# A ninth weight slot, work moved off the first expert, an earlier activation table, and thinner gate products, in a transformer block on one core

**Trace summary.** The page is one execution under the profiler, slowest core; times in us unless marked ns, Lnnn a source line. Parts: engine busy times, 40 slices in busy tenths (PEclk is TensorE's granted clock), DMA queues, the critical chain, the costliest instruction groups (busy, mean ns, idle before and its releaser), DMA issues.

```text
span 1406.3 us, 21550 instructions
## 1 busy us (share of the span) xinstructions
PE 1306.5 (93%) x9049; PEld 707.6 (50%) x9049; DVE 358.8 (26%) x866; ACT 310.0 (22%) x507; POOL 29.5 (2%) x62
## 2 busy tenths in 40 slices
PE   7999998999999899999899989999999999988997
PEld 6887777788779534333333333333333343333332
DVE  3337854422335412111211111111211121111211
ACT  2130122332111122212321132112211222112221
POOL 4000100000010000000000000000000000000000
PEclk9999999999999999999999999999999999999999
DMA  8634341111208789999999999999999999999996
GB/s 284 194 125 150 95 145 60 61 62 62 92 31 325 312 364 423 427 427 426 427 428 427 428 428 428 429 428 429 427 429 427 428 429 428 428 427 428 428 428 264
DMA packets 71503, 453.28 MB, mean 322 GB/s; under 512 B 4168, under 2 KB 43164, under 8 KB 46876
## 3 DMA queue, kind: packets, MB, share of 16 engines
q1 hardware_dynamic: 70700, 450.91, 78.1%
q0 software_dynamic: 704, 1.61, 0.4%
q10 hardware_dynamic: 48, 0.01, 0.0%
HBM read 451.46 MB, written 1.05 MB: 322 GB/s over the span
## 4 chain that ended last, share of the span: by engine, by line
PE 82%; DMA 10%; issue 4%; ACT 2%; DVE 2%; POOL 0%; ACTq 0%; DVEq 0%; SPq 0%; POOLq 0%
PE banks L1728 26%; PE banks L1741 14%; PE banks L935 9%; PE banks L994 6%; DMA arena<-w 5%; DMA shared_arena<-w 5%; PE banks L1716 4%; PE banks L1697 3%; PE banks L1751 3%; PE banks L933 2%; PE banks L1244 2%; PE banks L1081 2%; PE banks L1116 2%; ACT arena L1603 1%; PE banks L1185 1%
## 5 line engine op out<-in xcount | busy, mean ns | idle before, releaser
L1728 PE MATMUL banks<-shared_arena 128*64 128x512 f32 x1280 | 293.5, 607 | 2.7 <-DMA shared_arena<-w 1.9
L1520 DVE TENSOR_TENSOR arena<-banks,shared_arena 128x512 f32<-128x512 f32 x64 | 44.0, 687 | 739.0 <-PE banks L1751 739.0
L1728 PEld LDWEIGHTS banks<-shared_arena 128*64 128x64 f32 x1280 | 89.6, 137 | 195.4 <-issue 187.4
L1728 PE MATMUL banks<-arena,shared_arena 128*64 128x512 f32 x768 | 171.6, 595 | 3.1 <-DMA arena<-w 3.1
L1741 PE MATMUL banks<-shared_arena 128*64 128x512 f32 x640 | 146.2, 597 | 16.7 <-DVE arena L1494 11.1
L1603 ACT ACT_TABLE_LOAD x32 | 41.1, 1283 | 481.4 <-PE banks L1728 481.4
L1728 PEld LDWEIGHTS banks<-arena,shared_arena 128*64 128x64 f32 x768 | 53.3, 137 | 117.0 <-issue 109.5
L935 PE MATMUL banks<-arena 128*128 128x256 f32 x480 | 107.5, 386 | 1.1 <-DMA arena<-w_in 1.1
L935 PEld LDWEIGHTS banks<-arena 128*128 128x128 f32 x480 | 93.2, 195 | 16.4 <-issue 2.0
L994 PE MATMUL banks<-arena 128*128 128x256 f32 x384 | 92.5, 386 | 0.8 <-ACT shared_arena L831 0.8
L1741 PE MATMUL banks<-arena,shared_arena 128*64 128x512 f32 x384 | 87.7, 598 | 5.2 <-DVE arena L1494 5.2
(11 more groups left out here) (322 smaller groups left out, 1147.4 us busy)
## 6 DMA issues: line engine op xcount, KB each, us to landing
shared_arena<-w SPq DMA_DIRECT2D x120, 2048.0 KB, 24.7
arena<-w SPq DMA_DIRECT2D x72, 2048.0 KB, 25.4
arena<-w_in SPq DMA_DIRECT2D x30, 1024.0 KB, 5.2
arena<-w_mem_kv SPq DMA_DIRECT2D x4, 1024.0 KB, 5.0
arena<-w_out SPq DMA_DIRECT2D x4, 1024.0 KB, 5.1
arena<-p_mem SPq DMA_DIRECT2D x2, 1024.0 KB, 5.2
arena<-p_rwkv SPq DMA_DIRECT2D x2, 1024.0 KB, 5.1
arena<-x SPq DMA_DIRECT2D x2, 512.0 KB, 4.1
```

The source lines that it names most:

```text
L1520: tt(cut(g.hb.rearrange("p a n -> p (a n)"), k=8), cut(bank(TURN_BANK[h]), k=8), bias.unsqueeze(2).broadcast_to([P, 8, CAP]), ALU.add).the ...
L1728: ins = mm(bank(H_BANK[h])[CAP * gr:CAP * gr + CAP, :], g.x_cols[:, k, :], w[:, k % 2, h, gr], start=(k == 0), stop=(k == KD - 1))
```

**Starting point.**

| | before |
|---|---|
| median of 3 runs | 1411.44 us (1406.67 to 1412.67) |
| the profiled execution, its time | 1408.11 us |
| its span in the trace | 1406.3 us |
| TensorE busy | 1306.5 us, 93% |
| VectorE busy | 358.8 us, 26% |
| ScalarE busy | 310.0 us, 22% |
| HBM read | 451.46 MB, 322 GB/s over the span |
| chain that ended last | PE 82%, DMA 10%, issue 4%, ACT 2%, DVE 2% |

**Task.**

```python
x = mixer_sublayer(x, mem, ...)                    # 256 tokens x 1024
# in it: mixed = g0*(y_rwkv @ p_rwkv) + g1*(y_dil @ p_dil) + g2*(y_mem @ p_mem), g = sigmoid(h @ w_gate)
h = rms_norm(x, ln2)
logits = h @ w_router + b_router
top_vals, top_idx = top_k(logits, 4); gates = softmax(top_vals)
# each token goes to its four experts, in blocks of 64 tokens:
hb = xb @ w1[e] + b1[e]                            # w1[e]: 1024 x 2048
x_glu = minimum(hb[:, ::2], 7); x_lin = clip(hb[:, 1::2], -7, 7)
act = x_glu * sigmoid(1.702 * x_glu) * (x_lin + 1)
y = act @ w2[e] + b2[e]                            # w2[e]: 1024 x 1024
out = x + sum over a token's experts of gate * y
```

**Patch.** There are nine slots instead of eight; the ninth lies in space that the routing uses, so its first load waits until the routing's last splits are done, and b1 and b2 lie elsewhere. Groups of experts in a loop are three instead of four, and the last two experts stand outside the loop. The first chunk used frees its slot in two halves, and the very last chunk is loaded and awaited in two halves. The turns of b1 stand ahead of the last count of the routing, not in the first expert, and the products with b2 stand behind the third expert. ScalarE does a small Silu at the top of each expert. The gate products of the mixer are placed in eighths (two products of 128x256) instead of quarters: in attention one eighth stands before each of the two waits of a unit, where a quarter stood before one of them.

```diff
--- before.py
+++ after.py
@@ -63,8 +63,9 @@
 CHUNKS = 6
 W1C = 4
 HI = 5
-SLOTS = HI + LO // 2
-GROUP = 4
+SLOTS = HI + LO // 2 + 1
+GROUP = 3
+LOOPED = E // GROUP
 
 
 ROWS = {}
@@ -118,26 +119,26 @@
 
 
 
-GATE_PLACES = {("norms", 0): 8}
+GATE_PLACES = {("norms", 0): 16}
 for _u, _unit in enumerate(UNITS):
-    GATE_PLACES["attention", _u, 0] = 1 if _unit[0] == "mem" else 0
-    GATE_PLACES["attention", _u, 1] = 1 if _unit[0] == "dil" else 0
+    GATE_PLACES["attention", _u, 0] = 1
+    GATE_PLACES["attention", _u, 1] = 1
 for _r in range(4):
-    GATE_PLACES["grams", _r] = 1
+    GATE_PLACES["grams", _r] = 2
     for _lv in range(LEVELS - 1):
-        GATE_PLACES["level", _r, _lv] = 1 if _r < 3 or _lv < 2 else 0
-    GATE_PLACES["inner", _r] = 1 if _r < 3 else 0
-assert sum(GATE_PLACES.values()) == 4 * (C_PDIL - C_GATE)
-
-
-def gate_quarters(place):
+        GATE_PLACES["level", _r, _lv] = 2 if _r < 3 or _lv < 2 else 0
+    GATE_PLACES["inner", _r] = 2 if _r < 3 else 0
+assert sum(GATE_PLACES.values()) == 8 * (C_PDIL - C_GATE)
+
+
+def gate_eighths(place):
 
     before = sum(list(GATE_PLACES.values())[:list(GATE_PLACES).index(place)])
-    return [divmod(n, 4) for n in range(before, before + GATE_PLACES[place])]
-
-
-
-RAW_GATES = sum(n for place, n in GATE_PLACES.items() if place[0] in ("norms", "attention")) // 4
+    return [divmod(n, 8) for n in range(before, before + GATE_PLACES[place])]
+
+
+
+RAW_GATES = sum(n for place, n in GATE_PLACES.items() if place[0] in ("norms", "attention")) // 8
 
 
 class Own:
@@ -324,9 +325,11 @@
     g.sq = gflat[:, 4096:5120]
     g.prow = gflat[0:NROWS, 5120:5248]
 
-    parts, xl, xlT, g.b2raw, b1T, posj, gate, chosen, gateT, hot, selg, g.selT, sel, g.squares, rest, x_cols, acts = \
-        parts_of(area, parts=3072, xl=1024, xlT=1024, b2=1024, b1T=512, posj=256, gate=256, chosen=192, gateT=256,
-                 hot=256, selg=256, selT=256, sel=64, squares=256, rest=512, x_cols=512, acts=512)
+    parts, posj, gate, sel, x_cols, acts, chosen, gateT, hot, selg, g.selT, hl, hi5 = \
+        parts_of(area, parts=3072, posj=256, gate=256, sel=64, x_cols=512, acts=512, chosen=192, gateT=256, hot=256,
+                 selg=256, selT=256, hl=256, hi5=4096)
+    xl, xlT, g.squares, rest = parts_of(hi5, xl=1024, xlT=1024, squares=256, rest=512)
+    g.last_slot, b1T = hi5, g.ln2_row[:, 0:512]
     g.xn_parts = [cut(parts[:, 1024 * n:1024 * n + 1024].bitcast(BF16), i=NT) for n in range(3)]
     g.xl = xl.rearrange("p (q i n) -> p q i n", q=2, i=NT)
     g.xlT = xlT.rearrange("p (q k n) -> p q k n", q=2, k=2)
@@ -338,7 +341,7 @@
     g.b1raw = [y0, y_rwkv]
     hsb, hb, hg, hs = parts_of(g.hT.rearrange("p k n -> p (k n)"), hsb=1024, hb=512, hg=256, hs=256)
     g.hsb, g.hb, g.hg, g.hs = cut(hsb, h=2), cut(hb, k=4), cut(hg, k=2), cut(hs, k=2)
-    hl, g.ye = parts_of(ydm, hl=256, ye=512)
+    g.b2raw, g.ye = parts_of(ydm, b2=1024, ye=512)
     g.hl = cut(hl, k=2)
 
 
@@ -825,8 +828,8 @@
                 qk_root(q)
         def gates_out(place, func):
 
-            for n, quarter in gate_quarters(place):
-                if quarter == 3:
+            for n, eighth in gate_eighths(place):
+                if eighth == 7:
                     act.wait_ge(sem("proj_done"), C_GATE + n + 1)
                     nc.scalar.activation(g.gates[:, 2 * n:2 * n + 2], cut(bank(0), q=2), func) \
                         .then_inc(sem("gates_out"), 1)
@@ -981,19 +984,19 @@
 
         def gate(place):
 
-            for n, quarter in gate_quarters(place):
-                if quarter == 0:
+            for n, eighth in gate_eighths(place):
+                if eighth == 0:
                     load_wait(C_GATE + n)
                     if n == 0:
                         pe.wait_ge(sem("dil_out"), C_GATE - C_QK)
                     else:
                         pe.wait_ge(sem("gates_out"), n)
                 w = cut(g.ring(C_GATE + n), k=KD)
-                q, k0 = quarter // 2, KD // 2 * (quarter % 2)
-                for k in range(k0, k0 + KD // 2):
+                q, k0 = eighth // 4, KD // 4 * (eighth % 4)
+                for k in range(k0, k0 + KD // 4):
                     ins = mm(bank(0)[:, q * SEQ:(q + 1) * SEQ], w[:, k, q * P:(q + 1) * P], hT[:, k],
                              start=(k == 0), stop=(k == KD - 1))
-                if quarter == 3:
+                if eighth == 7:
                     ins.then_inc(sem("proj_done"), 1)
 
         def scores(u):
@@ -1263,8 +1266,10 @@
     x, ident = g.x, g.ident
 
     slots = g.hi_slots + [g.ring_lo[:, 2 * c:2 * c + 2].rearrange("p s n -> p (s n)") for c in range(LO // 2)]
+    slots.append(g.last_slot)
     arrived = [sem(f"wide{s}_arrived") for s in range(HI)] + [g.arrived[2 * c + 1] for c in range(LO // 2)]
-    filled = [0] * HI + [g.lo_loads[2 * c + 1] for c in range(LO // 2)]
+    arrived.append(sem("last_slot_arrived"))
+    filled = [0] * HI + [g.lo_loads[2 * c + 1] for c in range(LO // 2)] + [0]
 
     posj, gate, small = g.posj, g.gate, g.small
     logit, top8, tif, eio = (small[:, 0:64].rearrange("p (i e) -> p i e", i=NT),
@@ -1299,6 +1304,23 @@
             t = HI + s
             wait_used(NMIX - LO + 2 * s + 1)
             sp.dma_start(slots[t], expert_chunk(a, t // CHUNKS, t % CHUNKS)).then_inc(arrived[t], 16)
+        sp.wait_ge(sem("quarter_routed"), 8)
+        sp.wait_ge(sem("squares_set"), 2)
+        sp.wait_ge(sem("splits_done"), 1)
+        t = SLOTS - 1
+        sp.dma_start(slots[t], expert_chunk(a, t // CHUNKS, t % CHUNKS)).then_inc(arrived[t], 16)
+
+    def two_loads(sp, t, e, j, released, last=False):
+
+        k = 2 if j < W1C else 4
+        src = expert_chunk(a, e, j).rearrange("p (k n) -> p k n", k=k)
+        dst = slots[t % SLOTS].rearrange("p (k n) -> p k n", k=k)
+        for half in range(2):
+            if released[half]:
+                sp.wait_ge(sem(released[half][0]), released[half][1])
+            c = slice(k // 2 * half, k // 2 * (half + 1))
+            done = sem("last_half_arrived") if half and last else arrived[t % SLOTS]
+            sp.dma_start(dst[:, c], src[:, c]).then_inc(done, 16)
 
     def moe_sync(sp):
         def load_group(first, expert, start):
@@ -1308,15 +1330,24 @@
                 sp.dma_start(slots[t % SLOTS], expert_chunk(a, expert(t // CHUNKS), t % CHUNKS)) \
                     .then_inc(arrived[t % SLOTS], 16)
 
-        load_group(0, lambda m: m, SLOTS)
-        with sp.Fori(1, E // GROUP) as n:
+        two_loads(sp, SLOTS, SLOTS // CHUNKS, SLOTS % CHUNKS, (("first_half_used", 1), ("w_used", 1)))
+        load_group(0, lambda m: m, SLOTS + 1)
+        with sp.Fori(1, LOOPED) as n:
             load_group(n * GROUP, lambda m: bass.ds(n * GROUP + m, 1), 0)
+        last = (E - GROUP * LOOPED) * CHUNKS - 1
+        for t in range(last + 1):
+            sp.wait_ge(sem("w_used"), LOOPED * GROUP * CHUNKS + (t + 1 - SLOTS))
+            e, j = GROUP * LOOPED + t // CHUNKS, t % CHUNKS
+            if t == last:
+                two_loads(sp, t, e, j, (None, None), last=True)
+            else:
+                sp.dma_start(slots[t % SLOTS], expert_chunk(a, e, j)).then_inc(arrived[t % SLOTS], 16)
         count = further_blocks(sp)
         with sp.If(count > 0):
             with sp.Fori(0, count) as r:
                 e = further_expert(sp, r)
                 for j in range(CHUNKS):
-                    sp.wait_ge(sem("w_used"), r * CHUNKS + (E * CHUNKS + j + 1 - CHUNKS))
+                    sp.wait_ge(sem("w_used"), r * CHUNKS + (E * CHUNKS + j + 1 - CHUNKS // 2))
                     sp.dma_start(slots[j], expert_chunk(a, bass.ds(e, 1), j)).then_inc(arrived[j], 16)
         for n in range(2 * NT):
             i, c = n // 2, slice(512 * (n % 2), 512 * (n % 2) + 512)
@@ -1437,7 +1468,8 @@
         own.link(steps[1]())
         rank(1)
         own.link(steps[2]())
-        own.link(steps[3]())
+        steps[3]().then_inc(sem("splits_done"), 1)
+        dve.wait_ge(sem("splits_done"), 1)
         positions(1)
 
         def to_four(v):
@@ -1483,7 +1515,7 @@
         own.link(ins)
 
         dve.wait_ge(sem("b1_turned"), 1)
-        by_two = bank(7).rearrange("p (ht two g e) -> p two e ht g", ht=4, two=2, g=2)
+        by_two = bank(0).rearrange("p (ht two g e) -> p two e ht g", ht=4, two=2, g=2)
         to_two = g.b1T.rearrange("p e (ht two g) -> p two e ht g", ht=4, two=2)
         copy(to_two[:, 0], by_two[:, 0])
         ts(to_two[:, 1], by_two[:, 1], 1.0, None, ALU.add).then_inc(sem("b1_set"), 1)
@@ -1607,6 +1639,7 @@
                 act.wait_ge(sem("glu_set"), b * 2 + (h + 1))
                 nc.scalar.activation(g.hs, g.hg, ACT.Silu, scale=SWIGLU_ALPHA).then_inc(sem("silu_set"), 1)
 
+            nc.scalar.activation(g.stat[:, 62:63], g.stat[:, 63:64], ACT.Silu)
             h_out(0)
             h_out(1)
             silu(0)
@@ -1687,6 +1720,13 @@
         turn_quarter(7)
         route_quarter(6)
         route_quarter(7)
```

(61 more changed lines are left out.)

**Predicted.** The prediction took the stream of expert weights as the bound; 10 us of holes, 1.3 us of tail and 2.5 us of attention made about 14 us off 1411.4 us: 1397 us, between 1390 and 1404.

**After the run.** Faster: a run takes 1.6% less time than it did.

The kernel became faster: 1385.13 us (median of 4 runs, 1383.8 to 1387.3) against 1409.06 us for the kernel before (4 runs, 1405.79 to 1412.67). The ratio is 0.9842, 95% interval 0.9822 to 0.9862, so the change is worth 22.3 us, between 19.4 and 25.1 (ratio times 1409.06; the plain difference of the two medians is 23.9 us). The forecast started from a median of 1411.44 us in three runs; with the fourth run the median before is 2.4 us lower.

The account below looks back on a forecast made before the run.

Parts of the forecast that it names:

- The bound: Steady expert stretch: DMA busy throughout at 428 GB/s, 29.4 us per expert; end is stream start plus 192 chunks, holes and tail.
- The holes: First expert: of 14.7 us idle DMA, a ninth chunk and earlier slot releases win 10 us, leaving some 4.8 us.
- The table: Experts: second table load removed; steady part gains only TensorE slack for moved bias products, after the last up chunk 1.3 us.
- Attention: Mixer's attention: gate products before both waits of 3.8 and 2.4 us cover each; 2.5 us taken, moving the stream's start.
- The way to no gain: Stream still loses 14.7 us in second expert, thinner gates open attention waits: only 1.3 us left, 1410 us; within 0.5%: 0.08.

**Why the prediction had the right parts but too small a sum.**

The forecast was 1397 us, 14 us less; the measured time is 1385.13 us, and the gain 22.3 us, between 19.4 and 25.1. The main cause of the gain is that the stream of expert weights, which bounds the end, starts earlier and idles less, and that TensorE was made fast enough to follow it. Between the two traces, which are 22.1 us apart, the stream (from the first expert load issued to the landing of the last up chunk) starts 10.6 us earlier, is 10.6 us shorter, and the tail behind it is 0.9 us shorter. Two terms of the forecast were too small: attention, taken at 2.5 us and worth 6.1 us, and TensorE's clock in the mixer, which had no term and carries 4.8 us between the traces.

**The bound: right for the stream, but TensorE stood as close.** The forecast took the steady part as bound by DMA at 428 GB/s, 29.4 us per expert, and the end as start plus chunks plus holes plus tail. Both traces show 428 GB/s there, and the stream is what the chain ends in: last up chunk, then a tail of 22 to 23 us. The forecast also said that TensorE waits 33.37 us for that chunk. That is misread: 33.37 us is the time from the issue of the load to its landing, behind the loads ahead of it in the queue. TensorE worked through almost all of it and idled 0.76 us. Over all experts it waited only 5.0 us for weights in the kernel before.

**The holes: right, in size too.** The forecast was 10 us of the 14.7 us that the DMA engines idled during the first expert, by a ninth chunk already under way and by slots freed earlier. The idle time fell to 4.2 us, and the stream became 10.6 us shorter. With eight slots and everything else as changed it was 4.8 us longer, one load's time. The halves at the first refill are worth about 1 us in the trace; those of the last chunk are worth nothing, as forecast: the tail is 22.4 us with and without them. The 10.6 us are the smallest of three differences: two other kernels with the first expert as before, one with thinner gates alone and one with the early table alone, had streams of 959.8 and 958.4 us where the kernel before had 956.3, and the second product of the first expert took 5.3 us in them instead of 3.8, in a stretch of lower clock. With the turns of b1 out of the first expert that product took 3.83 us in all five traces. Against these two kernels the stream gained 12.8 and 14.2 us; how much of that is the clock is not shown.

**The table: the tail right, the slack underrated.** The forecast gave the removed table load 1.3 us in the tail; the trace has 0.9 us, and the kernel before with this part alone became 0.1 to 5.1 us faster, its tail 1.1 us shorter. In the steady part the forecast called it slack that only pays for the moved bias products. The slack was needed for the holes themselves: with the table loaded late again and all else as changed, the kernel took 1392.51 us instead of 1385.13, all waits on weights had gone and TensorE was 91% of the chain that ended last. From the first expert load to the end that kernel was 5.0 us faster than the kernel before, and the changed kernel 11.6 us. So the 10 us of the holes came out as forecast because the table load was gone as well, and how much slack they needed the forecast had not worked out. TensorE and the stream had been almost level before, so closing holes in one needed time off the other. The Trainium skill, "ScalarE: Activation LUTs", section "What ACT_TABLE_LOAD costs", measures a load at about 1283 ns, and the traces show the same 1283 ns; its section "Table sets: the hidden batching unit" says that copy lies in every set, and the traces agree: a Silu put ahead of the copies leaves one load per expert, 32 in all, where there were 64.

**Attention: the step that failed.** The forecast summed two waits of TensorE, 3.8 and 2.4 us, said that half as much work covers each, and then took only 2.5 us of them, without a reason for the smaller number. The waits fell from 6.2 us to a single one of 1.3 us, and the stretch of the mixer's gate loads fell from 124.39 us to 118.29 us, so by 6.1 us: 4.7 us less idle time of TensorE and 1.4 us less busy time for the same products. That is no chance of the clock: three traces with gates in quarters show 124.38 or 124.39 us, five with gates in eighths 118.28 or 118.29 us. An eighth is two products of 386 ns, about 0.8 us, and the longer group of waits, eight in number, had at most 0.5 us each, so each was covered whole. Half the work was too little in one place only, the first unit, where the wait grew from 0.45 to 1.3 us. This step was short by 3.6 us.

**The clock: a term that the forecast did not have.** The remaining 4.8 us between the two traces lie in the mixer's recurrence, where the traces of both kernels hold the same 670 products and the same 2.05 us without one. The granted clock was 0.92 there before and 1.00 after; eight products behind the same wait of 1.49 us took 3.66 us, nearly all at 1.2 GHz, in one trace and 2.00 us at 2.4 GHz in the other. This part took 61.43, 58.23 and 61.37 us in three traces with gates in quarters, and 56.62, 59.74, 59.78, 56.62 and 56.63 us in five with eighths. Kernels with an identical mixer differ by 3.1 us and more, so it depends on the execution and not on the change alone. The Trainium skill, "TensorE: Matmul & The Clock Gate", section "What's actually happening", says that the same kernel measures different numbers of slow products from run to run, according to the gate's phase at its start; these traces agree that the slow stretches differ between executions, in the middle of a kernel too, and do not show what decides. Whether the change also makes such stretches rarer is open: the mean loss is 3.7 us against 1.3 us, on three and five traces. Something of the kind is likely, for the gates alone were worth 7.2 to 15.2 us by the times, and only 6.1 us by attention, and their executions had a mean granted clock of 0.995 against 0.992 before. No kernel was run that separates the two.

Put together, 6.1 us of attention, 10.6 us of the stream and 0.9 us of the tail make 17.6 us; attention's part came out the same in every trace, and the stream's is the least that any pair shows. 14 us were forecast. What lifts 17.6 to 22.1 between the two traces is the recurrence's clock, less 0.4 us elsewhere in the mixer. The attention step alone does not carry the time out of the stated range: 3.6 us more would have made the forecast about 1393 us. The rest is the clock's term and the 2.4 us by which the kernel before was faster in the comparison than in the three runs that the forecast started from.

The way to no gain that the forecast named, holes that only move and new waits in attention, did not happen: in the second and third expert, from 510 to 540 us, the DMA engines moved 424 to 428 GB/s, and attention had fewer waits, not more.

**What to carry to other kernels.**

Whether a piece of filler covers a wait is read from the single waits, not from their total: eight waits of at most 0.5 us vanished behind 0.8 us of work each, while the same 0.8 us, where 1.5 us had stood, let the first unit's wait grow from 0.45 to 1.3 us. Where a weight stream is the bound, count its idle time from the first load on: here, where the queue ran dry once, an extra slot was worth 4.8 us, one load's time. A load's time from issue to landing is no wait of the engine that uses it; the engine's own waits say how much an earlier stream can give, 5.0 us here. And where the stream and the engine that eats it are nearly level, time taken off one pays only together with time taken off the other: the early table alone gave 2.7 us, and its removal from the whole cost 7.4 (6.5 between the traces).

**What the runs showed of the hardware.**

The clock loss in the recurrence comes in few sizes: 0, 1.6, 3.1 and 4.8 us over eight traces of the same products, with TensorE busy for all but 2.05 us of the stretch. And a half-clock stretch costs by where it falls. In the changed kernel one lies in the third expert:

```profile
551.38 6.46 PE L1777 MATMUL banks<-shared_arena 128*64 128x512 f32 x16
```

Sixteen such products take about 3.6 us otherwise. The weights kept coming at 423 GB/s from 540 to 640 us, which against 428 is 1.2 us of idle DMA for 2.9 us of slower products, where in the mixer, with TensorE as the bound, the loss counts in full: the 4.8 us of the recurrence are 4.8 us by which the expert loads start later. The slow products stand right behind those with b2. The changed kernel without any load in halves had them there too (6.23 us), and that with the late table in part (4.99 us); with eight slots, and with the gates in quarters, the sixteen took 3.9 and 3.8 us behind the same products with b2, so the order of work alone does not decide it.
